# Tokens loaded with features on partitions: TensorE sums the squares, the factors are spread as a row, GpSimd scales the tiles, three keys in flight

## The diff under test

The sequence is loaded transposed by the host as x_feat, a tile being 128 features by 1024 tokens. ScalarE and VectorE square a half each of every tile; TensorE sums the squares over the features with the square as the stationary operand and a column of 1/1024, so that the means stand one token per partition. After root and reciprocal, eight diagonals (four on VectorE, four on ScalarE) are spread by eight products with ones to a row over all partitions, and ScalarE copies that row to SBUF. VectorE scales feature tile 0, GpSimd tiles 1 to 7, and hf is then made from SBUF; the transposes and their four ScalarE and VectorE steps on token tiles are gone. The own tokens are squared on ScalarE, summed over tiles by GpSimd and over partitions by one product. Key 2 advances with keys 0 and 1, one feature tile behind, in banks 4 and 5, with a third buffer of W_hi and W_lo. The first 16 ada tiles read the condition from PSUM. The chunk of key 0 is loaded ahead of the tokens; the condition and the first part of vec come over ScalarE's queue, the rest of vec later. The context row and the context tokens come later. The diff is cut to this; deleted helpers are those of the listing above.

```diff
 for _h in range(HEADS):
+    _scores = [("score", 3 * _h - 3 + _g) for _g in range(3)]
     if _h == 0:
-        JOBS += [("key", 0), ("key", 1), ("ctx_row", 0), ("ctx_row", 1)]
+        JOBS += [("key", 0), ("key", 1)]
+    elif _h == 1:
+        JOBS += [("key", 2), ("key", 3)] + _scores + _two_ada()
     else:
-        JOBS += [("key", 2 * _h)] + (_two_ada() if _h > 1 else []) + [("score", 3 * _h - 3 + _g) for _g in range(3)]
-        JOBS += [("key", 2 * _h + 1)] + _two_ada()
+        JOBS += [("key", 2 * _h)] + _two_ada() + _scores + [("key", 2 * _h + 1)] + _two_ada()
     JOBS += [("query", 2 * _h), ("query", 2 * _h + 1)]
...
     JOBS += [("glu_gate", _k), ("glu", _k)]
-JOBS += [("swish", _k) for _k in range(KT)]
+JOBS += [("swish", _k) for _k in range(KT)] + [("ctx_row", 0), ("ctx_row", 1)]
 JOBS += [("decay_sum", 0)]
...
 SPLIT_NO = {job: s for s, job in enumerate(SPLITS)}
-NRAW, NSPLIT = 8, 2
+NRAW, NSPLIT = 8, 3
 CHUNKS, CHUNK_OF = [], {}
...
         r = Region(*R_P)
-        x_own, hf = r("x_own", [P, 2, D]), r("hf", [P, 2, HALF_TOK])
-        x_cols, own_diag = r("x_cols", [P, KT, WIDE]), r("own_diag", [P, WIDE])
+        sq, hf = r("sq", [P, 2, LAT]), r("hf", [P, 2, HALF_TOK])
+        x_cols = r("x_cols", [P, KT, WIDE])
+        rst_row, diag = sq[:, 0, :], sq[:, 1, :].rearrange("p (t n) -> p t n", n=P)
         P32 = at("P32", [P, NS, HEADS, MID], R_P[0])
...
+        cond_ps = ps[:, COND_BANK:COND_BANK + 2, :].rearrange("p a n -> p (a n)")
+
         Fv = lambda x: x.bitcast(F32)
...
         def _(sp):
-            sp.dma_start(c_in[:, :], a["cond"]).then_inc(c_in_ok, 16)
-            sp.dma_start(vec[:, :], a["vec"]).then_inc(vec_in, 16)
             for c in range(N_CHUNK):
                 if c == 0:
-                    for t in range(NS):
-                        sp.dma_start(x_all[:, t, :], a["x_seq"][t * P:(t + 1) * P, :]).then_inc(x_in[t], 16)
+                    for k in range(KT):
+                        sp.dma_start(x_feat[:, k, :], a["x_feat"][k * P:(k + 1) * P, :]).then_inc(x_in[k], 16)
                 if c == CHUNK_OF["ada", 4]:
-                    sp.dma_start(x_own[:, 0, :], a["x_own"][0:P, :]).then_inc(x_in[8], 16)
-                    sp.dma_start(x_own[0:OWN_REST, 1, :], a["x_own"][P:WIDE, :]).then_inc(x_in[9], 16)
-                if c == CHUNK_OF["ada", KT - 1]:
                     sp.dma_start(x_cols[:, :, :], a["x_cols"].rearrange("p (k n) -> p k n", k=KT)).then_inc(x_cols_in, 16)
                 if c == CHUNK_OF["ada", KT - 1] + 2:
+                    sp.dma_start(vec[:, VEC["taps"]:NVEC], a["vec"][:, VEC["taps"]:NVEC]).then_inc(late_vec_in, 16)
                     sp.dma_start(ctx_in[:, :], a["ctx_cond"]).then_inc(ctx_in_ok, 16)
...
                     sp.dma_start(tab[:, TAB["mask"]:NTAB], a["tab"][:, TAB["mask"]:NTAB]).then_inc(late_tab_in, 16)
-                if c == CHUNK_OF["gate_ret", 1]:
+                if c == CHUNK_OF["gate_ret", 0] + NRAW:
+                    sp.wait_ge(*filled(("mix_tok", KT - 2)))
                     sp.dma_start(x_ctx[:, :], a["x_ctx"]).then_inc(x_ctx_in, 16)
...
                 b = BANK["own_rows", 0]
-                pe.wait_ge(diag_ok, 2)
+                pe.wait_ge(own_sum_ok, 1)
+                pe.wait_ge(ada_ok, 2 * KT)
                 bank_free(b, USE["own_rows", 0])
-                mm(ps[:, b, 0:P], ones[:, :], own_diag[:, 0:P], True, True)
-                mm(ps[:, b, P:WIDE], ones[0:OWN_REST, :], own_diag[0:OWN_REST, P:WIDE], True, True).then_inc(full[b], 1)
+                mm(ps[:, b, 0:WIDE], mean_d[:, :], hO[:, 0, :], True, True).then_inc(full[b], 1)
...
+            def token_means():
+
+                for k in range(KT):
+                    for half, ready in enumerate((sq_act, sq_dve)):
+                        pe.wait_ge(ready, k + 1)
+                        for t in range(4 * half, 4 * half + 4):
+                            last = mm(ps[:, MEAN_BANK, t:t + 1], sq[:, k % 2, t * P:(t + 1) * P], mean_d[:, 0:1], k == t == 0, k == KT - 1 and t == NS - 1)
+                    last.then_inc(sq_used, 1)
+
+            def token_rows():
+
+                keep_awake(AWAKE_ROOT)
+                for half, ready in enumerate((diag_dve, diag_act)):
+                    pe.wait_ge(ready, 4)
+                    for t in range(4 * half, 4 * half + 4):
+                        last = mm(ps[:, ROW_BANK + half, t % 4 * P:(t % 4 + 1) * P], ones[:, :], diag[:, t, :], True, True)
+                    last.then_inc(row_ok, 1)
+                keep_awake(AWAKE_KEY)
+
             def turn(n):
                 k, half = divmod(n, 2)
-                job = ("turn", n)
-                b = BANK[job]
-                if n == 0:
-                    pe.wait_ge(xn_ok, 1)
-                    keep_awake(AWAKE_FIRST)
-                pe.wait_ge(xn_ok, 4 + 4 * half)
-                bank_free(b, USE[job])
-                for t in range(4):
-                    last = pe.transpose(ps[:, b, t * P:(t + 1) * P], x_all[:, 4 * half + t, k * P:(k + 1) * P], ident[:, :])
-                last.then_inc(full[b], 1)
-                if n == 3:
-                    keep_awake(AWAKE_LAST)
                 if half and k:
...
                     key_step(1, k - 1)
+                    if k > 1:
+                        key_step(2, k - 2)
...
             def key(i):
+                if i == 2:
+                    return
                 for k in range(KT - 1 if i < 2 else 0, KT):
...
                 last.then_inc(full[BANK["key", i]], 1)
+                if i == 1:
+                    for k in range(KT - 2, KT):
+                        last = key_step(2, k)
+                    last.then_inc(full[BANK["key", 2]], 1)
...
+            act.dma_start(c_in[:, :], a["cond"]).then_inc(c_in_ok, 16)
+            act.dma_start(vec[:, 0:VEC["taps"]], a["vec"][:, 0:VEC["taps"]]).then_inc(vec_in, 16)
             act.wait_ge(c_ps_ok, 1)
             act.activation(c_row[:, :], ps[:, 4:6, :].rearrange("p a n -> p (a n)"), ACT.Silu).then_inc(cs_ok, 1)
+            act.wait_ge(cs_ok, 1)
+            copy(cond_ps, c_row[:, :]).then_inc(cs_ps_ok, 1)
             act.wait_ge(lg_arg, 1)
...
             act.activation(ln_row[:, 0:1], ones[:, 0:1], ACT.Sqrt)
-            def token_squares(n):
...
+            for k in range(KT):
+                act.wait_ge(x_in[k], 16)
+                if k >= 2:
+                    act.wait_ge(sq_used, k - 1)
+                act.activation(sq[:, k % 2, 0:HALF_TOK], x_feat[:, k, 0:HALF_TOK], ACT.Square).then_inc(sq_act, 1)
+            act.wait_ge(sq_used, KT)
+            act.activation(ssq[:, :], ps[:, MEAN_BANK, 0:NS], ACT.Sqrt, bias=eps[:, :]).then_inc(root_ok, 1)
+            act.wait_ge(rst_ok, 1)
+            for t in range(4, NS):
+                copy(diag[:, t, :], ident[:, :], scale=rst[:, t:t + 1]).then_inc(diag_act, 1)
             split_hi(SPLITS[0])
+            act.wait_ge(row_ok, 2)
+            copy(rst_row[:, HALF_TOK:LAT], ps[:, ROW_BANK + 1, :]).then_inc(row_sb_ok, 1)
+            act.wait_ge(xn_ok, 1)
+            copy(rst_row[:, 0:HALF_TOK], ps[:, ROW_BANK, :]).then_inc(row_sb_ok, 1)
...
-                act.wait_ge(*freed(("own_rows", 0)))
+                act.wait_ge(own_ok, 1)
                 act.activation(hO[:, k, :], x_cols[:, k, :], ACT.Identity, bias=sh1[:, k:k + 1], scale=hscale[:, k:k + 1]).then_inc(hO_ok, 1)
...
                 k, half = divmod(n, 2)
-                job = ("turn", n)
-                act.wait_ge(*filled(job))
+                tok = slice(half * HALF_TOK, (half + 1) * HALF_TOK)
+                if k:
+                    act.wait_ge(xn_rest_ok, k)
+                else:
+                    act.wait_ge(xn_ok, n + 1)
                 if n >= 2:
                     act.wait_ge(h_lo_ok, n - 1)
-                b = BANK[job]
                 act.wait_ge(mod_ok, k + 1)
-                act.activation(hf[:, n % 2, :], ps[:, b, :], ACT.Identity, bias=sh1[:, k:k + 1], scale=hscale[:, k:k + 1]).then_inc(free[b], 1)
-                act.wait_ge(*freed(job))
-                copy(h_hi[:, k, half * HALF_TOK:(half + 1) * HALF_TOK], hf[:, n % 2, :]).then_inc(h_hi_ok, 1)
-                if n == 1:
-                    split_hi(SPLITS[1])
+                act.activation(hf[:, n % 2, :], x_feat[:, k, tok], ACT.Identity, bias=sh1[:, k:k + 1], scale=hscale[:, k:k + 1]).then_inc(hf_ok, 1)
+                act.wait_ge(hf_ok, n + 1)
+                copy(h_hi[:, k, tok], hf[:, n % 2, :]).then_inc(h_hi_ok, 1)
+                if n in (1, 3):
+                    split_hi(SPLITS[(n + 1) // 2])
                 if n == 8:
-                    token_squares(3)
-                if n == 10:
-                    token_roots(3)
+                    act.wait_ge(x_cols_in, 16)
+                    act.activation(hO[:, :, :], x_cols[:, :, :], ACT.Square).then_inc(own_sq_ok, 1)
+                if n == 2 * KT - 3:
+                    b = BANK["own_rows", 0]
+                    act.wait_ge(*filled(("own_rows", 0)))
```

(150 more changed lines are left out.)

24 lines of the change are left out of this document (1 added, 23 removed).

## What the kernel has to compute

```python
def rms_norm(x, w):
    y = xf * lax.rsqrt(jnp.mean(xf * xf, axis=-1, keepdims=True) + EPS)
    return (y * w.astype(jnp.float32)).astype(x.dtype)

def trunk_layer(x, mod, ...):                    # x is (1, 1024, 1024) for the latent tokens
    sh1, sc1, g1, sh2, sc2, g2 = jnp.split(mod, 6, axis=-1)   # mod = silu(cond) @ ada_w + ada_b
    h = rms_norm(x, n1_pre) * (1 + sc1) + sh1
    proj = h @ w_in                              # q, k, v, g_ret, u_a, u_b, gates
    ...                                          # rotary q and k, two retention scans, group norm
    ret_out = (jax.nn.silu(g_ret) * o) @ ret_w_out
    ...                                          # GLU, depthwise conv of width 31, layer norm
    x = x + g1 * rms_norm(mixed @ w_mix_out, n1_post)
    ...                                          # up-projection, conv of width 3, SwiGLU
    x = x + g2 * rms_norm((jax.nn.silu(a) * gl) @ ffn_w_down, n2_post)
```

## Where the time went without the edit

| | before |
|---|---|
| time, median (lowest to highest) | 544.85 us (544.76 to 544.93) |
| profiled execution | 543.89 us |
| span of its slowest core | 542.1 us |
| TensorE busy, share of the span | 513.0 us, 95% |
| VectorE busy, share of the span | 368.3 us, 68% |
| ScalarE busy | 185.6 us, 34% |
| GpSimd busy | 59.2 us, 11% |
| TensorE share of the chain that ended last | 85% |
| ada tile on VectorE, 128x1024, mean before 78 us | 1351 ns |
| hf on ScalarE, 128x512 from PSUM, mean | 771 ns |
| h_lo on VectorE, 128x512, mean before 78 us | 684 ns |
| W_lo on GpSimd, 128x1024, mean | 2479 ns |
| granted TensorE clock, 34 to 41 us; 41 to 62 us | 0.76; 1.00 |
| DMA share, 20 to 62 us | 0.98 to 1.02 |

### One profiled run, no edit

The page is one execution under the profiler, slowest core; times in us unless marked ns, Lnnn a source line. Parts: engine busy times, 40 slices in busy tenths (PEclk is TensorE's granted clock), DMA queues, the critical chain, the costliest instruction groups (busy, mean ns, idle before and its releaser), DMA issues.

```text
span 542.1 us, 8988 instructions; the slowest of 8 cores (539.1 to 542.1 us)
## 1 busy us (share of the span) xinstructions
PE 513.0 (95%) x3516; PEld 486.0 (90%) x3516; DVE 368.3 (68%) x814; ACT 185.6 (34%) x373; POOL 59.2 (11%) x57
## 2 busy tenths in 40 slices
PE   2779999999999999999999999999989999999994
PEld 0757788888889999999999999999989999999993
DVE  2698889898986799998879666356466655441003
ACT  6679740110102422522121365423623332332010
POOL 0020035335171100000000000000060000000000
PEclk9989999999999999999999999999999999999998
DMA  7999952656748567557549979999939999998831
GB/s 214 331 342 324 321 209 81 231 194 205 252 165 273 176 215 233 155 170 276 176 115 298 289 246 296 259 343 344 318 121 295 324 338 341 316 306 258 267 121 45
DMA packets 37423, 132.58 MB, mean 245 GB/s; under 512 B 4047, under 2 KB 5583, under 8 KB 37253
## 3 DMA queue, kind: packets, MB, share of 16 engines
q1 hardware_dynamic: 36069, 131.13, 74.4%
q10 hardware_dynamic: 1312, 0.88, 0.6%
HBM read 131.12 MB, written 0.87 MB: 243 GB/s over the span
## 4 chain that ended last, share of the span: by engine, by line
PE 85%; DMA 7%; ACT 3%; DVE 2%; SPq 1%; issue 1%; POOL 1%; ACTq 0%; POOLq 0%
PE ps L456 84%; DMA W<-chunks 7%; PE ps L512 1%; SPq L432 1%; POOL W_lo L1056 1%; ACT hf L845 1%; ACT h_ctx L805 1%; ACT W_hi L723 0%; DVE y L1501 0%; DVE y L1500 0%; ACT x_own L749 0%; ACT h_hi L723 0%; ACT L902 0%; DVE gn_v L1408 0%; DVE row_a L1497 0%
## 5 line engine op out<-in xcount | busy, mean ns | idle before, releaser
L456 PE MATMUL ps<-m,W 128*128 128x150 f32 x832 | 108.1, 291 | 1.4 <-DMA W<-chunks 0.7
L456 PEld LDWEIGHTS ps<-m,W 128*128 128x128 f32 x832 | 106.8, 189 | 2.8 <-issue 1.3
L456 PE MATMUL ps<-hO,W 128*128 128x150 f32 (+1 forms) x768 | 108.9, 302 | 0.5 <-ACT sig_r L902 0.5
L456 PEld LDWEIGHTS ps<-hO,W 128*128 128x128 f32 x768 | 107.5, 191 | 1.8 <-issue 0.8
L1330 DVE SCALAR_TENSOR_TENSOR conv_y<-u,vec,conv_y 128x150 f32<-128x150 f32 x240 | 70.3, 367 | 0.0
L1143 DVE SCALAR_TENSOR_TENSOR W<-W,c_row 128x1024 f32<-128x1024 f32 x48 | 61.5, 1319 | 0.1
L456 PE MATMUL ps<-h_hi,W_hi 128*128 128x512 f32 x128 | 51.9, 405 | 1.9 <-ACT h_hi L723 1.8
L456 PE MATMUL ps<-h_hi,W_lo 128*128 128x512 f32 x128 | 50.3, 394 | 1.9 <-POOL W_lo L1056 1.9
L456 PE MATMUL ps<-h_lo,W_hi 128*128 128x512 f32 x128 | 50.6, 395 | 0.4 <-DVE h_lo L1202 0.4
L456 PE MATMUL ps<-g,W 128*128 128x148 f32 x352 | 44.5, 289 | 0.0
L456 PEld LDWEIGHTS ps<-g,W 128*128 128x128 f32 x352 | 44.4, 190 | 0.0
(11 more groups left out here) (222 smaller groups left out, 714.1 us busy)
## 6 DMA issues: line engine op xcount, KB each, us to landing
W<-chunks SPq DMA_DIRECT2D x233, 512.0 KB, 6.9
x_all<-x_seq SPq DMA_DIRECT2D x8, 512.0 KB, 11.5
tab<-tab SPq DMA_DIRECT2D x1, 1440.0 KB, 19.0
x_cols<-x_cols SPq DMA_DIRECT2D x1, 720.0 KB, 13.7
xO<-x_mid ACTq DMA_DIRECT2D x1, 600.0 KB, 12.7
x_own<-x_own SPq DMA_DIRECT2D x1, 512.0 KB, 12.4
x_ctx<-x_ctx SPq DMA_DIRECT2D x1, 512.0 KB, 6.0
tab<-tab SPq DMA_DIRECT2D x1, 381.0 KB, 14.5
```

Of the source, the lines that this page charges most:

```text
L456: mm = lambda out, l, r_, start, stop: pe.matmul(out, l, r_, start=start, stop=stop)
```

## Timing with the edit

Run time went up by 5.7%.

The changed kernel is slower: its ratio to the kernel before is 1.0572, 95% interval 1.0545 to 1.0598, about 575.7 us against 544.6. The forecast was 540 us.

The account below looks back on a forecast made before the run. TensorE was taken to bound the opening once it has its first key tiles; 6 us of transposes plus about 3 us of slack and slow clock, less 4 us for exclusion, gave 5 us: 540 us, range 534.5 to 545.

Parts of the forecast that it names:

- the term for TensorE's added work: Opening: little added on TensorE lies after its start; no size was given for it.
- the first tile of h: Opening: it depends on the last x tile, the factors' row and ada tiles 0 and 1; near 28 us as before.
- Three keys in flight: After the opening: VectorE rotates three keys in a row, without stall, having some 9 us of waiting between 62 and 165 us.
- Exclusion of VectorE by GpSimd: Feature feed: h_lo can wait behind GpSimd; 0.5 to 1 us per tile and 2 us at the start, 4 us in all.
- the prediction's way to the slow side: Feed: GpSimd and VectorE exclude each other throughout, last h tile near 80 us, kernel 552 us; slower by over 2%: 0.04.
- A gain in the feed: Opening: perfectly fed, TensorE finishes three keys 8 to 10 us sooner; net gain 5 us after the 4 us allowance.
- 6 us of transposes: Opening after 34.3 us: 56 transposes removed from TensorE, about 0.87 us per eight, 6 us saved.
- 3 us of slack and slow clock: Opening: about 3 us saved on TensorE besides the transposes, from slack and slow clock.
- TensorE as the limit of the opening: Opening: with its first key tiles TensorE is the limit; its only wait after 34.3 us is 0.4 us for an h_hi.

## Afterwards

### Why the prediction was wrong

The prediction expected 5 us of gain, 540 us; the changed kernel took 575.7 us against 544.6, 31 us more.

**The main cause of the 31 us is the way the squares are summed, and the step that failed is the term for TensorE's added work.** The prediction wrote "Added on TensorE: little that lies after its start", put the first tile of h near 28 us "as before", and never priced the 64 products that turn squares into means, although they lie ahead of that start and delay it. They run as 128 passes, each loading a fresh 128x128 stationary operand for one moving column, at 0.215 us each. In the timeline of TensorE after (start us, us, instruction, idle before):

```profile
11.93 27.66 PE L466 MATMUL ps<-mean_d,sq 128*128 128x1 f32 x128 [5.73 <-ACT sq L781]
```

They end at 39.6 us, and the chain behind them (root, reciprocal, diagonals, row, first scaling, first h_hi) brings the first key matmul to 48.0 us, 20.2 of the 31 us later than the 27.8 before. With 22 of the 64 products the first key matmul came at 31.8 us and the kernel was 18 us faster, by its ratio of 1.0241 against 1.0572. The trace before held the price, in the 48 passes of 128 columns that kept TensorE awake (the first line is of its timeline, the second has the loads up to 20 us: duration in ns as minimum, median and maximum, first and last start):

```profile
16.59 7.97 PE L456 MATMUL ps<-ones,ident 128*128 128x128 f32 x48 [10.45 <-DVE x_all L1180]
L456 PEld LDWEIGHTS ps<-ones,ident x17: 286/333/333, 16.6 to 19.9; 128*128 128x128 f32 x17
```

All 48 took 7.8 us up to the next instruction, 0.16 us each, and the first 16 took 0.21 us each. By these two figures 128 passes are an estimated 21 to 26 us, ahead of everything.

**Part of that price is the clock.** While the sums run, a load takes 333 ns. That is its duration at a granted clock of 0.50 later in the same trace, against 192 ns at 1.00. The stretch from 54 to 56 us, one of its loads, and the loads of the 128-column products right behind the sums:

```profile
54.00:56.00 2.00, 2.00 (x6) 1.53 (x5) 2.00 (x5) 1.45 (x4) 1.47 (x1) 0.50 1.09 283
54.31 0.33 PEld L466 LDWEIGHTS ps<-h_hi,W_hi 128*128 128x128 f32 x1
L466 PEld LDWEIGHTS ps<-ones,ident x16: 192/333/333, 39.4 to 42.5; 128*128 128x128 f32 x16
```

So the sums ran at the 1.2 GHz level though the engine was listed as busy for 26.98 of 27 us. The single column is not what lengthens the load: the products behind the sums, with 128 columns, still began with loads of 333 ns. With 128 moving columns per product instead of 1 the loads fell to 192 ns, the sums took 16.2 us instead of 27.7, and the kernel became 13 us faster (ratio 1.0333). The Trainium skill, TensorE: Matmul & The Clock Gate, section "Part 1: The HAM clock gate", says that the gate between the two levels is set by how busy the engine has recently been; the trace agrees that the level follows what the engine does: it stayed at 1.2 GHz while the passes moved one column, and rose to 2.4 GHz while they moved 128.

**Three keys in flight: the prediction said that VectorE's three rotations in a row would cause no stall, since VectorE waited for some 9 us in the heads.** That step failed. The three keys finish within a few us of each other, VectorE is 19.41 of 20 us busy from 95 to 115 us, and TensorE then waits for VectorE to multiply the first scores by their mask, 5.9 us in one piece, because query 3 needs that bank of PSUM. Here are first TensorE's and then VectorE's timeline after:

```profile
114.67 2.23 PE L466 MATMUL ps<-hO,W 128*128 128x150 f32 x16
122.75 4.37 PE L466 MATMUL ps<-hO,W 128*128 128x150 f32 x16 [5.86 <-DVE P L1346]
```

```profile
113.61 3.44 DVE L1339 TENSOR_TENSOR M<-M,tab 128x1200 f32<-128x1200 f32 x1
...
117.08 1.23 DVE L1281 TENSOR_TENSOR t<-ps,tab 64x1024 f32<-64x1024 f32 x1
...
120.81 1.22 DVE L1302 TENSOR_TENSOR K<-K,t 128x1024 f32<-128x1024 f32 x1
122.07 1.54 DVE L1346 TENSOR_TENSOR P<-ps,M 128x450 f32<-128x450 f32 x3
```

The clock is down behind the idle stretch (0.77 over 115 to 130 us), where 16 passes of a query take 4.37 us instead of 2.23, so the stretch from the first head's scores to the second's takes 23.6 us instead of 15.0, 8.6 us more. Two runs place it: with key 2 computed whole, the stretch took 15.0 us as in the kernel before; and with sums and scaling lightened, leaving 12 us of rotation out on VectorE made the kernel another 7 us faster, again with 15.0 us. The waiting that the prediction counted on was spread over the heads: from 62 to 165 us before, VectorE waited for TensorE 6.3 us in four waits of at most 2.0 us, and the first head could not draw on the later ones.

The lines show two more parts of this wait, which no run tried alone. The changed order computes key 3 ahead of the first head's scores, so its rotation, 5.0 us from 117.08, stands ahead of them on VectorE too; before, the scores came first. And the product of the masks takes 3.44 us instead of 1.41, beside GpSimd's W_lo, which adds 2.0 us. Leaving the three keys in flight but putting the scores back ahead of key 3 might have removed most of the 5.9 us; that is an estimate from these rows.

**Exclusion of VectorE by GpSimd: the mechanism was right and the size about right.** The prediction allowed 4 us for h_lo standing behind GpSimd. With the scaling reduced to one column the kernel became 5.6 us faster, give or take 4, the feed of the keys 5.8 us shorter, and a pair of h_lo fell from 3.48 to 1.28 us. The Trainium skill, SBUF — State Buffer, section "SBUF: two separate sides", calls this port pair "an exclusive lock, not a bandwidth split", held for the whole instruction and wanted by a VectorE operation with two SBUF inputs; the trace agrees, as the ada sums with their second operand in PSUM kept 1.21 us beside GpSimd. As the prediction's way to the slow side this named the wrong cause: it foresaw 552 us by it alone, and it was worth 5.6.

**A gain in the feed was there, though its parts were not separated.** The stretch from the first key matmul to the end of the first head's scores and key 3, without the context row, took 66.8 us before and 60.8 us in the changed kernel when GpSimd did not scale: 6 us saved, where the prediction had 6 us of transposes and 3 us of slack and slow clock before its allowance for the exclusion. With the scaling it took 66.6, so the scaling gave back nearly all that the transposes and the third key had brought. With the scaling and key 2 computed whole it took 75.8: without the third key the new feed was 9.0 us slower than the old, with its transposes gone. The transposes after 34.3 us were 48 and not the 56 that the prediction counted; at 1.03 us per eight they took the 6 us all the same.

**TensorE as the limit of the opening.** The prediction rested this on a single wait of 0.4 us after 34.3 us. That is so on core 3; core 4 waited 3.5 us from 34.5 to 110 us in the same execution (1.7 for W_lo, 1.0 for h_hi, 0.8 for h_lo), so TensorE alone did not set the pace of the opening there.

What stays open: of the 4.3 us lost behind the second head's start, 2.0 are the context row's products that moved there; TensorE's waits for weights grew there from 0.8 to 2.0 us, and the rest was not tried. How much of the 5.9 us wait is the order of the jobs is open too. Of the 4 us by which even 22 products start the keys late (31.8 against 27.8 us), the parts were not separated.

### What to carry to other kernels

Price every new use of TensorE per pass, loads included, ahead of the first useful product: with a fresh stationary operand for each, a pass of one moving column took 0.215 us here, as much as one of 128 columns at the same clock level (0.21 us), and 128 columns at the faster level took 0.11. Widening the moving side, which lifted the clock, won 13 us here without other work; putting the changing operand on the moving side was not tried. When work is gathered so that one engine hands over three results at once, add up what the next engine needs for all of them until its first result that others wait for; waits read as a sum over later stages are no reserve for the first.

### What the runs showed of the hardware

- A product with 128 times the moving columns was faster: 128 passes of 128 columns took 16.2 us, of one column 27.7 us. At the 1.2 GHz level the two cost the same, 0.21 us a pass.
- The profile's granted clock read 1.00 from 12 to 39 us, while the loads of the same stretch took 333 ns, as they do at 0.50 in the stretch around 54 to 56 us. In the opening of this trace the level is better read from the duration of a load than from that column.
- GpSimd's 128x1024 product also stretched a VectorE operation of 128x1200 from 1.41 us (before) to 3.44 us; both of its inputs lie in SBUF. Here GpSimd's product was that of W_lo, not the scaling.
